# Triangular inverses over all four 64x64 quadrants, with other products between their levels, and slot weights carried as columns of a turn

### What is the reference?

```python
def chunk_gated_delta(q, k, v, g, beta, s0):        # chunks of 64 tokens, 4 heads, 2 directions
    ...
    a_mat = jnp.einsum('nbhik,nbhjk->nbhij', kb, kc) * decay * strict
    rhs = jnp.concatenate([vc * bc[..., None], kb * jnp.exp(gcum)[..., None]], axis=-1)
    sol = lax.linalg.triangular_solve(a_mat + jnp.eye(C, dtype=f32), rhs, left_side=True,
                                      lower=True, unit_diagonal=True)
    ...

def rwkv_direction(r, w, k, v, kk, a, s0):
    def step(S, xs):
        sa = jnp.einsum('bhvk,bhk->bhv', S, -kk_t)
        S = (S * w_t[:, :, None, :] + sa[..., None] * (kk_t * a_t)[:, :, None, :]
             + v_t[..., None] * k_t[:, :, None, :])
        return S, jnp.einsum('bhvk,bhk->bhv', S, r_t)
    ...

def routed_experts(x, eidx, ew, w_gu, w_down):      # 64 experts, top 8, D_EXPERT = 256
    ...
    def expert_block(args):
        tok_b, e = args
        return swiglu(x[tok_b], w_gu[e], w_down[e])
    y = lax.map(expert_block, (row_tok.reshape(n_blocks, MOE_BLOCK), block_e)).reshape(rows, D)
    return jnp.zeros_like(x).at[row_tok].add(y * row_w[:, None])
```

### Which lines change?

The solve is written anew. One orientation of the inverse (Tm) is kept between levels; its transpose comes from 128-wide turns of pairs of heads (`turn_pairs`, eight a level, emptied by ACT). X is now the product of the whole unmasked matrix with Tm, over all four quadrants of the array, and DVE applies the level's mask as it takes X out of PSUM (both halves in one instruction where their banks are neighbours); Y is subtracted from Tm straight out of PSUM. The last level accumulates the transposed inverse. POOL's masking, its buffers and its semaphores go. Products that stood before the solves (qk, kS, qS, part of the next layer's modulation, the low-rank gates; PK, RS, R for the second solve) and the DVE work on them are put between levels; some DVE work (the right side of group 0, kdec, the scaling of kS and qS) goes to ACT. In the experts the routing weights are split into three bf16 parts that stand as six more columns beside the identity, so that the product that turns the one-hot matrix carries them along; ACT adds the three parts. The weighted one-hot matrix and the product with ones go, and the turn of the one-hot matrix moves from behind the activations' turn of its own pair to ahead of the down projection of the pair before.

```diff
-def solve_tiles(kind):
+def fillers(l, kind, k):
+    if kind == "gdn":
+        return [[(("qk", g), "V") for g in range(2)],
+                [(("kS", 1), "A"), (("qS", 1), "A")],
+                [(("half", l + 1, 0, 1), "V")] * bool(ahead_parts(l)) +
+                [((s, g), "A") for g in range(2) for s in ("wdT", "gdT")],
+                [((s, g), "V") for g in range(2) for s in ("wpre", "apre")],
+                [(("rgate", g), "A") for g in range(2)] + [(("modT", l + 1, 0), "V")] * bool(ahead_parts(l))][k]
+    return [[(("PK", 0, d, e), "V") for d in range(2) for e in range(2)],
+            [(("PK", 1, d, e), "V") for d in range(2) for e in range(2)],
+            [(("cc", 1), "A"), (("S0T", 1), "V")] + [(("RS", e), "A") for e in range(2)],
+            [(("R", 0), "A")],
+            [(("R", 1, e), "A") for e in range(2)]][k]
+
+
+def solve_tiles(l, kind):
     both = [(g, b) for g in range(2) for b in range(2)]
-    t = [(("T1", kind, g, b), "A") for g, b in both]
-    for k in range(1, LEVELS):
-        t += [(("X", kind, g, k, b), "V") for g, b in both]
+    t = []
+    for k in range(LEVELS):
         for g in range(2):
-            t += [(("Y", kind, g, k, b), "A") for b in range(2)] * (k < LEVELS - 1)
-            t += [(("YT", kind, g, k, b), "AV"[b]) for b in range(2)]
+            t += [(("X", kind, g, k, b), "V") for b in range(2)]
+            t += [(("TT", kind, g, k - 1), "A")] * (k > 0)
+        if k < LEVELS - 1:
+            t += [(("Y", kind, g, k, e), "V") for g, e in both] + fillers(l, kind, k)
+    t += [(("YT", kind, g, e), "A") for g, e in both]
     t += [(("U", kind, g, b), "AV"[b]) for g, b in both]
     t += [(("V", kind, g, b), "AV"[b]) for g, b in both]
...
+                def half(b):
+                    return slice(64 * b, 64 * b + 64)
+
+                QUADRANTS = [(0, 0), (1, 1), (0, 1), (1, 0)]
+
+                def solve(ki, fill):
 
                     kind = KINDS[ki]
-
-                    def blocks(out, lhsT, rhs):
-
+                    Z, Tt = Zm[kind], TT[kind]
+
+                    def to_heads(g, k):
+                        out = [tile(l, ("X", kind, g, k, b)) for b in range(2)]
+                        if k == 0:
+                            pe.wait_ge(at_ready, l * 4 + (2 * ki + g + 1))
+                        else:
+                            need(l, ("Y", kind, g, k - 1, 1))
+                        for q in range(4):
+                            for b, e in QUADRANTS:
+                                d, h = q // 2, 2 * (q % 2) + e
+                                ins = pe.matmul(out[b][half(e), 64 * q:64 * q + 64], AT[g][half(b), d, h, half(b)],
+                                                Tm[g][half(b), d, h, :] if k else eye[half(b), :], start=True, stop=True,
+                                                skip_group_check=True)
+                                if q == 3 and b != e:
+                                    ins.then_inc(filled, 1)
+
+                    def turn_pairs(g, k):
+                        b = tile(l, ("TT", kind, g, k))
+                        need(l, ("Y", kind, g, k, 1))
+                        pe.nop().then_inc(narrow_turns, 1)
+                        for q in range(4):
+                            d, h = q // 2, 2 * (q % 2)
+                            last = pe.transpose(b[:, 128 * q:128 * q + 128],
+                                                Tm[g][:, d, h:h + 2, :].rearrange("p h n -> p (h n)"), ident)
+                        last.then_inc(filled, 1)
+                        pe.nop().then_inc(narrow_turns, 1)
+
+                    def to_blocks(g, k):
+                        out = [tile(l, ("Y", kind, g, k, e)) for e in range(2)]
+                        need(l, ("X", kind, g, k, 1))
+                        if k:
+                            need(l, ("TT", kind, g, k - 1))
+                        for q in range(4):
+                            for e, b in QUADRANTS:
+                                ins = pe.matmul(out[e][half(b), 64 * q:64 * q + 64],
+                                                Tt[g][half(e), q, b, :] if k else eye[half(e), :], Z[g][half(e), b, q, :],
+                                                start=True, stop=True, skip_group_check=True)
+                                if q == 3 and e != b:
+                                    ins.then_inc(filled, 1)
+
+                    def last_level(g):
+                        out = [tile(l, ("YT", kind, g, e)) for e in range(2)]
+                        need(l, ("TT", kind, g, LEVELS - 2))
+                        for q in range(4):
+                            for e, b in QUADRANTS:
+                                pe.matmul(out[e][half(b), 64 * q:64 * q + 64], eye[half(e), :], Tt[g][half(e), q, b, :],
+                                          start=q == 0, stop=False, skip_group_check=True)
+                        need(l, ("X", kind, g, LEVELS - 1, 1))
+                        for q in range(4):
+                            for e, b in QUADRANTS:
+                                ins = pe.matmul(out[e][half(b), 64 * q:64 * q + 64], Z[g][half(e), b, q, :],
+                                                Tt[g][half(e), q, b, :], start=False, stop=True, skip_group_check=True)
+                                if q == 3 and e != b:
+                                    ins.then_inc(filled, 1)
+
+                    for k in range(LEVELS):
+                        for g in range(2):
+                            to_heads(g, k)
+                            if k:
+                                turn_pairs(g, k - 1)
+                        if k < LEVELS - 1:
+                            for g in range(2):
+                                to_blocks(g, k)
+                            fill(k)
+                    for g in range(2):
+                        last_level(g)
+                    for g in range(2):
+                        out = [tile(l, ("U", kind, g, b)) for b in range(2)]
+                        need(l, ("YT", kind, g, 1))
+                        if kind == "gdn":
+                            if g:
+                                pe.wait_ge(rhs_ready, l + 1)
+                            else:
+                                pe.wait_ge(rhs0_ready, l + 1)
+                        elif g:
+                            need(l, ("R", 1, 1))
+                        else:
+                            need(l, ("R", 0))
                         for d in range(2):
                             for h in range(HEADS):
                                 c0 = 64 * (4 * d + h)
                                 for b in range(2):
-                                    rows_b = slice(64 * b, 64 * b + 64)
-                                    w = rhs[rows_b, :] if len(rhs.shape) == 2 else rhs[rows_b, d, h, :]
-                                    ins = pe.matmul(out[b][rows_b, c0:c0 + 64], lhsT[rows_b, d, h, :], w, start=True,
-                                                    stop=True, skip_group_check=True)
+                                    ins = pe.matmul(out[b][half(b), c0:c0 + 64], TN[g][half(b), d, h, :],
+                                                    R[kind][g][half(b), d, h, :], start=True, stop=True, skip_group_check=True)
                                     if d == 1 and h == HEADS - 1:
                                         ins.then_inc(filled, 1)
-
-                    for g in range(2):
...
                         pe.wait_ge(act_done, free)
-                    pe.wait_ge(w_ready, n + 1)
                     pe.nop().then_inc(narrow_turns, 1)
                     for k in range(KD):
                         for s in range(2):
@@ -1321,17 +1394,19 @@
                     if free is not None:
                         pe.wait_ge(t_ready, free)
                     pe.nop().then_inc(narrow_turns, 1)
+                    pe.wait_ge(w_ready, n + 1)
                     for f in range(2):
-                        pe.transpose(P[:, tb, 128 * f:128 * f + 128], act_[i][:, 128 * f:128 * f + 128], ident)
+                        last = pe.transpose(P[:, tb, 128 * f:128 * f + 128], act_[i][:, 128 * f:128 * f + 128], ident)
+                    last.then_inc(t_full, 1)
+
+                def turn_onehot(i, n, free=None):
+
+                    pe.wait_ge(oh_ready, n + 1)
+                    if free is not None:
+                        pe.wait_ge(t_ready, free)
+                    pe.nop().then_inc(narrow_turns, 1)
                     for g in range(2):
-                        last = mm(P[:, tb, 256 + 128 * g:384 + 128 * g], oh[i][:, g, :], identb, True, True)
-                    last.then_inc(t_full, 1)
-
-                def weigh(i, n):
-
-                    for g in range(2):
-                        last = pe.matmul(P[:, gb, 0:1], ow[i][:, g, :], cst("ones")[:, 0:1], start=g == 0, stop=g == 1,
-                                         skip_group_check=True)
```

(190 more changed lines are left out.)

395 lines of the change are left out of this document (165 added, 230 removed).

### What did one profiled run look like?

The page is one execution under the profiler, slowest core; times in us unless marked ns, Lnnn a source line. Parts: engine busy times, 40 slices in busy tenths (PEclk is TensorE's granted clock), DMA queues, the critical chain, the costliest instruction groups (busy, mean ns, idle before and its releaser), DMA issues.

```text
span 1915.7 us, 35317 instructions
## 1 busy us (share of the span) xinstructions
PE 1744.4 (91%) x14178; PEld 1014.0 (53%) x14178; DVE 638.7 (33%) x1291; ACT 479.1 (25%) x1031; POOL 289.8 (15%) x368
## 2 busy tenths in 40 slices
PE   5999778889999999999869997797899999999995
PEld 2456668545555555555434566684555555555552
DVE  1154775342222222222122556853422222222222
ACT  1134544231111111111122345342311111111111
POOL 0000505038500000000000014140584000000000
PEclk8999889889999999999989998898899999999998
DMA  9986200357999999999567730004499999999991
GB/s 383 332 254 264 90 4 4 118 198 305 404 395 391 404 394 394 393 390 397 231 250 277 250 144 3 4 3 155 194 360 406 386 401 391 394 402 392 400 388 47
DMA packets 98733, 526.29 MB, mean 275 GB/s; under 512 B 12752, under 2 KB 23592, under 8 KB 41672
## 3 DMA queue, kind: packets, MB, share of 16 engines
q1 hardware_dynamic: 81024, 505.51, 66.9%
q10 hardware_dynamic: 17608, 19.36, 3.4%
HBM read 515.14 MB, written 1.90 MB: 270 GB/s over the span
## 4 chain that ended last, share of the span: by engine, by line
PE 82%; DVE 9%; ACT 2%; issue 2%; DMA 2%; DVEq 1%; PEldq 0%; ACTq 0%; SPq 0%; PEld 0%
PE P L1313 23%; PE P L757 17%; PE P L1349 12%; PE P L1295 9%; PE P L1361 6%; PE P L968 6%; DVE W L1885 2%; DVE PR L1885 2%; PE P L1333 1%; DVE ring L1885 1%; DMA ring<-in_ada_w 1%; PE P L797 1%; PE P L1278 1%; DMA ring<-in_w_in 1%; DVE small L1885 1%
## 5 line engine op out<-in xcount | busy, mean ns | idle before, releaser
L1313 PE MATMUL P<-ring,PR 128*64 128x512 f32 x2080 | 457.6, 592 | 2.1 <-DVE PR L2426 1.4
L1313 PEld LDWEIGHTS P<-ring,PR 128*64 128x64 f32 x2080 | 151.4, 137 | 295.3 <-issue 295.3
L757 PE MATMUL P<-ring,hT 128*128 128x512 f32 (+2 forms) x640 | 254.0, 557 | 7.3 <-ACT hT L1485 2.6
L1349 PE MATMUL P<-W,z 128*64 128x512 f32 x1040 | 237.5, 598 | 2.3 <-ACT z L1804 2.3
L1885 DVE TENSOR_TENSOR y_parts<-P,y_parts 128x512 fp32r<-128x512 f32 x130 | 83.8, 686 | 342.0 <-ACT y_parts L1813 342.0
L757 PEld LDWEIGHTS P<-ring,hT 128*128 128x128 f32 x640 | 117.6, 193 | 139.5 <-issue 126.2
L1295 PE MATMUL P<-z,PR 128*128 128x128 bf16 x2080 | 178.2, 219 | 1.0 <-DVE z L1885 1.0
L1295 PEld LDWEIGHTS P<-z,PR 128*128 128x128 bf16 x2080 | 135.6, 98 | 53.1 <-issue 53.1
L2430 DVE SCALAR_TENSOR_TENSOR PR<-P,small,PR 128x256 f32<-128x256 f32 x65 | 43.3, 666 | 356.4 <-ACT PR L1799 356.4
L1813 ACT ACTIVATE y_parts<-P 128x512 fp32r<-128x512 f32 x130 | 70.5, 595 | 324.8 <-PE P L1349 324.8
L1361 PE MATMUL P<-y_parts,onehot_turned 128*128 128x512 f32 x520 | 139.8, 412 | 6.3 <-DVE y_parts L1885 6.3
(11 more groups left out here) (383 smaller groups left out, 1986.9 us busy)
## 6 DMA issues: line engine op xcount, KB each, us to landing
ring<-in_moe_w_gu SPq DMA_DIRECT2D x130, 2048.0 KB, 10.6
W<-in_moe_w_down SPq DMA_DIRECT2D x130, 1024.0 KB, 9.4
ring<-in_ada_w SPq DMA_DIRECT2D x24, 2048.0 KB, 11.7
ring<-in_w_in SPq DMA_DIRECT2D x20, 1024.0 KB, 14.0
ring<-in_w_out SPq DMA_DIRECT2D x4, 2048.0 KB, 9.9
W<-z ACTq DMA_DIRECT2D x16, 336.0 KB, 8.2
ring<-in_shared_w_gu SPq DMA_DIRECT2D x2, 2048.0 KB, 8.4
ring<-in_w_in SPq DMA_DIRECT2D x4, 672.0 KB, 7.0
```

The lines of the kernel that those rows point to most:

```text
L757: return pe.matmul(out, lhsT, rhs, start=start, stop=stop)
L1313: last = pe.matmul(P[64 * s:64 * s + 64, gb, :], xe[i][:, k, 64 * s:64 * s + 64], v3(ring[s0 + s][:, :], KD)[:, k, :], start=k == 0, stop= ...
L1349: last = pe.matmul(P[64 * s:64 * s + 64, xy[h], :], aeT[i][:, f, 64 * s:64 * s + 64], down[s0 + s][:, f, 512 * h:512 * h + 512], start=f = ...
```

### How long did it take before?

| what | before |
|---|---|
| time, median of 3 | 1925.45 us (1923.73 to 1930.0) |
| the profiled execution | 1917.48 us, span 1915.7 us |
| granted TensorE clock, mean | 0.952 |
| PE busy | 1744.4 us (91%) |
| PEld busy | 1014.0 us (53%) |
| DVE busy | 638.7 us (33%) |
| ACT busy | 479.1 us (25%) |
| POOL busy | 289.8 us (15%) |
| HBM read | 515.14 MB, 270 GB/s over the span |
| the chain that ended last | PE 82%, DVE 9%, ACT 2%, issue 2%, DMA 2% |

### What happened to the run time?

Run time went down by 3.1%.

| what | after |
|---|---|
| time, median of 4 | 1867.49 us (1854.9 to 1874.12); before, in the same comparison, 1925.69 us (1923.73 to 1930.0) |
| ratio to before | 0.9687, 95% interval 0.9632 to 0.9742: faster by 58 us, 3.1% |
| the profiled execution | 1854.9 us, span 1853.0 us |
| granted TensorE clock, mean | 0.950 (before 0.952) |
| PE, PEld busy | 1692.2 us, 950.7 us |

The profiled execution is the fastest of the four; the others lie 10 to 19 us above it, at mean clocks of 0.941 to 0.944.

The account below looks back on a forecast made before the run. It took TensorE alternating with a PSUM hand-over to bound the solves, and never-idle TensorE with a 98.3% busy weight queue the experts' loop. 1925 - 60 (solves) - 20 (experts) = 1845 us, between 1810 and 1885.

Parts of the forecast that it names:

- 60 from the solves: Solves, two layers: 15 us off each first and second solve, from shorter levels and VectorE work moved between levels.
- 20 from the experts: Experts' loop: dropping the weighing products, 0.39 us a pair, gives 17 to 25 us over 65 pairs, taken as 20.
- the queue could only take up its idle 1.7%: Experts' loop: weight queue, 98.3% busy, limits the gain, so only 0.27 us of 0.39 us a pair counts.
- the level with its fillers inside: Solves: a new level takes 4 to 5 us including its fillers, instead of 6.5 us without.
- let only a few us come back: First solve: about 4 us of the gain return, since fillers and decay work now stand in the queues.
- 36 us for the levels: Solves: five old levels and an opening against six new ones save 9 us in each solve.
- 24 us for moving work between them: Solves: 10 us of VectorE work before the first and half of 17 us before the second move between levels.
- the 17 us in front of the second solve: Before the second solve: VectorE works from 279.54 us until nearly 296.63 us; half of this moves inside.
- The strongest way to the other side: Solves: no quadrant overlap, drained array, lower clock; 9 us levels add 60 us, 1948 us in all; slower given 0.03.

### Why was the prediction right in direction and range, and too high on the gain?

It said 1845 us, between 1810 and 1885; measured were 1867.49 us. It forecast 80 us from two parts, 60 from the solves and 20 from the experts; the kernel gave 58.

**The main cause.** TensorE sets the time in both places, and it got less to do in both: its busy time fell from 1744.4 to 1692.2 us. With only the experts' part of the change the kernel took 1900.8 us, with only the solves' part 1888.7 us, against 1925.1 us before: 24 us and 36 us, 60.7 us together, against 58 us for the whole.

**Experts: the mechanism right, the bound wrong, the size close.** The prediction took 0.39 us a pair off for the product with a column of ones and let at most 0.27 us of it count, since the weight queue was 98.3% busy. A pair went from 15.91 to 15.45 us, 0.46 us: the product's 0.39 us, 0.10 us more because the combining products behind it got shorter (1.95 to 1.85 us), less 0.02 us for the six columns. Two layers' stretches of the experts shortened by 28 us in the trace. The step that failed is that the queue could only take up its idle 1.7%: it went on to 99.9% busy and from 396 to 408 GB/s. That it was never the bound is shown by leaving out half of the down weights: queue 0.87 busy, the pair 15.45 us as before. The trace of before had it too: its transfers waited for TensorE in 330 of 400 us, and TensorE for nothing.

**Solves: the step that failed is the level with its fillers inside.** The prediction put a level at 4 to 5 us with its fillers (other products, moved between the levels) inside, against 6.5 us without in the old kernel. It took 9 us off each solve for that, and of the work moved in it let only a few us come back: 15 us a solve, 60 us for four. In the trace 4.1 us is a level without fillers. With them levels took 5.7 to 10.0 us in layer 0 and 5.0 to 9.4 us in layer 1. One of 7.6 us holds 3.7 us of filler, so 3.5 of the 3.7 us lengthen it: in bare levels TensorE is already busy 9.4 of 10 us. The run with most fillers issued twice settles that further filler is paid in full: about 32 us of TensorE time more, and the kernel 32 us slower. The first solves (from the attention to their end) came out 10.9 and 8.8 us shorter, the second ones (from there on) 1.2 and 7.3 us, where 15 us each were forecast.

**How it splits between levels and interleaving is not settled.** The forecast was 36 us for the levels and 24 us for moving work between them. With all fillers and the work that goes with them ahead of the solves, the four solves are 8.0, 5.5, 7.6 and 5.6 us shorter than before, 27 us. That kernel took 1880.1 us; less the experts' 24 us that leaves 21 us, and the interleaving, the way to 1867.5 us, 13 to 15 us (ratios 0.9764 and 0.9687). But that kernel leaves 6.6 and 6.3 us of products behind VectorE's work in front of the second solves that the old order had under it. This speaks for more than 21 us of levels and for less than 13 to 15 us of interleaving; by how much stays open, since it also takes the sigmoids and the decay work off the end of the first solve. The prediction also read the 17 us in front of the second solve wrongly in part: VectorE works there until 290.9 us, and the last 5.6 us before 296.63 us are TensorE's own products. And a level of the old kernel came every 6.5 us, not 6.4.

**Part of the shortfall in the trace is clock.** The 60 products behind the first solves, which the change leaves alone, took 7.63 us in the profiled execution before and 10.81 us in that after, in both layers, 6.4 us together:

```profile
254.47 7.63 PE P L757 x60
```

```profile
241.43 10.81 PE P L772 x60
```

From 245 to 250 us the granted clock was 0.50 in the whole change, where the old kernel had 1.00 from 255 to 260 us. It does not come from the new solves alone: with the old solves and only the experts' part the 60 products took 10.8 us as well, and with the fillers ahead 10.8 us in layer 0 and 7.6 us in layer 1. The second solve of layer 0 took 47.4 us at a mean clock of 0.82, that of layer 1 42.0 us at 0.96. Why the clock differs in these stretches was not isolated.

**ScalarE's share at the end of the first solve.** Its four sigmoids and their table load stand behind the last turned pairs and hold the inverse for 3.5 us in layer 0. Moved two levels earlier they shorten the end of the first solve by 3.0 us in layer 0 and 3.8 us in layer 1, of which 2.1 and 3.8 us are left when the level in which they now stand is counted too. VectorE's decay work takes their place in the chain. The kernel then took 1855.5 us, ratio 0.9618 (0.9584 to 0.9651), but that interval overlaps the whole change's, and the two profiled spans differ by 0.9 us: a gain in the time of the kernel is likely and not shown.

**The strongest way to the other side** was a level of 9 us through drained quadrants and a lower clock, 1948 us in all. The turns cost 0.59 us a group at full clock and 1.04 us at half, and the chain shows no gap behind them; levels with fillers took 5.0 to 10.0 us. So the forecast of slow levels was half right, but their length was mostly filler work that had left its old place. That 1867 us lies inside the range owes something to its width of 75 us: the solves' term was 24 us too high and the experts' 4 us too low.

### What carries over to other kernels?

Work put in the gaps of a dependent chain gains only up to the idle time of the engine that it runs on: measure the gaps of that engine first (here it was busy 9.4 of 10 us), and count work beyond that at full price, and only the other engines' work as gained. A queue that shows 98% busy is not yet a bound while the engine that it feeds has no gap; leaving out part of its bytes tells. When work is moved behind the last step of a chain, look at what every engine does between that step and the first use of its result, table loads included. An experiment that undoes a move should put the work back where it stood: a new order in front can cost as much as the move gained.

### What was not expected of the hardware?

- The weight queue moved 408 GB/s at 99.9% where it had moved 396 GB/s at 98.3%; both were as fast as TensorE freed its slots, and with half the down weights left out it ran at 346 GB/s and 0.87.
- The runs with the change spread by 19 us (1854.9 to 1874.1 us) where those of before in the same comparison spread by 6 (7 and 9 in the later ones). The time goes roughly with the mean granted clock: 1842.0 us at 0.956 and 1863.8 us at 0.942 for the kernel with the earlier sigmoids, but 1854.0 and 1863.7 us both at 0.947. In the two traces compared, of the whole change and of half the down weights, the clock of the experts' loop was 1.00, and the differences lay in the projections, the attention and the mixers (0.94 instead of 1.00 from 100 to 150 us). What makes the clock of these stretches vary from run to run stays open.
- The same 60 products behind the first solve took 7.6 or 10.8 us with the old solve ahead of them, and 7.6, 10.8 or 12.6 to 12.9 us with the new one.
- Four quadrants instead of two made a group of 64x64 fp32 products 1.6 times as fast (0.62 instead of 0.98 us), not twice.
